# Compressed blocks of an attention layer: hidden products in three single-cycle terms, one kv head on each row half of TensorE

### What does this kernel compute?

```python
# per kv head; x: [blocks, 32, 64], pe: [32, 64], w1: [32, 64, 128], w2: [128, 64]
hidden = gelu(einsum('nlq,lqf->nf', x + pe, w1))   # once for keys, once for values
out = hidden @ w2                                   # 255 blocks a sequence, 63 in the prompt
```

### What does the change do?

Activations and weights of the hidden products are split into a rounded high part and the rest, both `float32r`, and each product becomes three terms (high by high, high by rest, rest by high), each of one pass. Each term is one matmul per kv head: head 0 uses partitions 0 to 63, head 1 uses 64 to 127, and each writes its own PSUM bank. A token's weights are 64 rows, so they are loaded twice, once for each half. ScalarE copies a whole 128 by 512 chunk of transposed rows (high part), VectorE subtracts it from the chunk in PSUM (rest). The high part of the weights takes the place of `hT`, which is stored in DRAM in the S5 phase and read back in the prompt phase. The side work of the previous sequence is spread over the chunks. The diff, cut to its core:

```diff
+TERMS = ((0, 0), (0, 1), (1, 0))
...
+            sp.dma_start(d["hT_kept"], hT[:, :, 0:TOK]).then_inc(kept, 16)
...
-        w1 = sb("w1", [P, 2, LP, CH])
+        CC, RING, AHEAD = LP // 2, 4, 2
+        w1_at = nc.sbuf_base
+        w1 = sb("w1", [P, 2, CL, CH])
+        w1_lo = nc.alloc_sbuf_tensor_at("c_w1_lo", [P, 2, CL, CH], F32R, offset=w1_at)
+        w1_hi = nc.alloc_sbuf_tensor_at("c_w1_hi", [P, 2, CL, CH], F32R, offset=hT_at)
+        w1_parts = (w1_hi, w1_lo)
...
-        x = [sb(f"x{s}", [P, CS * KVW]) for s in range(4)]
-        xT = [sb(f"xT{v}", [P, CS // 2, 2, NCP]) for v in range(2)]
+        x = [sb(f"x{s}", [P, CS, NKV, DH]) for s in range(4)]
+        xT = [[sb(f"xT_{part}{k}", [P, 2 * NCP + 2], F32R) for part in ("hi", "lo")] for k in range(RING)]
...
-        t_ps = [pb(f"t{k}", [P, 4, P]) for k in range(2)]
-        h_ps = [pb(f"h{v}", [P, 512]) for v in range(2)]
-        w2_ps = pb("w2", [P, 512])
...
-                sp.dma_start(w1[:, n, :, :], bass.AP(d[a].tensor, 0, [(CH, P), (P * CH, LP), (1, CH)])).then_inc(w_ld, 16)
+                for h in range(NKV):
+                    sp.dma_start(w1[h * DH:(h + 1) * DH, n, :, :], d[a].rearrange("z l q f -> q (z l) f")).then_inc(w_ld[n], 16)
...
+            def fill(b, v, c):
+
+                rows = rows_in(b)
+                if c == 0:
                     if prompt(b):
                         pe.wait_ge(prompt_ld[v], 16)
                     else:
+                        for i in range(2):
+                            pe.wait_ge(x_ld[2 * v + i], 16 * b + 16)
+                for l in range(2):
+                    for i in range(1 if prompt(b) else 2):
+                        col = l * pitch(b) + i * P
+                        ins = pe.transpose(t_ps[c % AHEAD][:, col:col + rows], x[2 * v + i][0:rows, 2 * c + l, :, :].rearrange("n h c -> n (h c)"),
+                                           ident[0:rows, 0:rows])
                 ins.then_inc(t_done, 1)
+
+            def hidden(b, v, c):
+                n = pitch(b)
+                if first(b) and c == 0:
+                    pe.wait_ge(w_low, v + 1)
+                if c == 0 and not first(b):
                     pe.wait_ge(h_read, 2 * b + v - 1)
+                for l in range(2):
+                    for half in range(2):
+                        for e, (wp, xp) in enumerate(TERMS):
+                            for h in range(NKV):
+                                rows = slice(h * DH, (h + 1) * DH)
+                                ins = pe.matmul(h_ps[v][:, h, 0:n], w1_parts[wp][rows, v, 2 * c + l + CS * half, :],
+                                                xT[c % RING][xp][rows, l * n + half:l * n + half + n],
+                                                start=(c == 0 and l == 0 and half == 0 and e == 0),
+                                                stop=(c == CC - 1 and l == 1 and half == 1 and e == 2))
+                ins.then_inc(used, 1)
...
+                for v in range(2):
+                    for c in range(CC):
+                        pe.wait_ge(x_low, at(b, v, c) + 1)
+                        if ahead(b, v, c, AHEAD) is not None:
+                            fill(*ahead(b, v, c, AHEAD))
+                        if not first(b):
+                            if (v, c) == (0, 4):
+                                grouped(b - 1)
+                            if (v, c) == (0, 6):
+                                values(b - 1)
+                            if (v, c) == (1, 0):
+                                attend(b - 1)
+                            if (v, c) == (1, 2):
+                                spread(b - 1)
+                        if (v, c) == (1, 5):
+                            keys(b)
+                        if (v, c) == (1, 7) and not prompt(b):
+                            scores(b)
+                        hidden(b, v, c)
+
+            pe.wait_ge(k_ld, 64)
+            pe.transpose(s_ps[:, 0:CL], pe_nat[:].rearrange("l v q -> l (v q)"), ident[0:CL, 0:CL]).then_inc(peT_done, 1)
+            pe.wait_ge(peT_set, 1)
+            for v in range(2):
+                pe.wait_ge(w_ld[v], 32)
+            for l in range(CL):
+                for v in range(2):
+                    rows = slice(v * DH, (v + 1) * DH)
+                    ins = pe.matmul((a_ps, s_ps)[v][:, CL:CL + 1], w1[rows, v, l, :], peT[rows, l:l + 1], start=(l == 0), stop=(l == CL - 1))
+            ins.then_inc(hb_done, 1)
+            for c in range(AHEAD):
+                fill(0, 0, c)
+            pe.wait_ge(w2_ld, 32)
+            pe.wait_ge(hb_set, 2)
+            pe.wait_ge(padded, 2 * RING)
...
+            for v in range(2):
+                act.wait_ge(w_ld[v], 32)
+                act.activation(w1_hi[:, v], w1[:, v], ACT.Copy).then_inc(w_high, 1)
...
+            def high(b, v, c):
+                act.wait_ge(t_done, at(b, v, c) + 1)
+                if not (first(b) and v == 0 and c < RING):
+                    act.wait_ge(used, at(b, v, c) - RING + 1)
+                n = 2 * pitch(b)
+                act.activation(xT[c % RING][0][:, 0:n], t_ps[c % AHEAD][:, 0:n], ACT.Copy).then_inc(x_high, 1)
...
+            for v in range(2):
+                dve.wait_ge(w_high, v + 1)
+                dve.wait_ge(hb_done, 1)
+                dve.tensor_tensor(w1_lo[:, v], w1[:, v], w1_hi[:, v].bitcast(F32), ALU.subtract).then_inc(w_low, 1)
...
+            def low(b, v, c):
+                dve.wait_ge(x_high, at(b, v, c) + 1)
+                n = 2 * pitch(b)
+                dve.tensor_tensor(xT[c % RING][1][:, 0:n], t_ps[c % AHEAD][:, 0:n], xT[c % RING][0][:, 0:n].bitcast(F32),
+                                  ALU.subtract).then_inc(x_low, 1)
...
+            sp.dma_start(r["hT"][:, :, 0:TOK], d["hT_kept"]).then_inc(h_ld, 16)
+            sp.wait_ge(h_ld, 16)
```

More of the change, by code:

```diff
@@ L8 @@
 I32 = mybir.dt.int32
+F32R = mybir.dt.float32r
 ALU = mybir.AluOpType
@@ L1194, in phase_compress, with ahead @@
         first = lambda b: isinstance(b, int) and b == 0
-        later = lambda b: not isinstance(b, int) or b >= 2
         prompt = lambda b: isinstance(b, int) and b == PR
+        last = lambda b: isinstance(b, int) and b == PR - 1
+        rows_in = lambda b: SEQ // CS if prompt(b) else P
+        pitch = lambda b: SEQ // CS if prompt(b) else NCP
+        blocks = lambda b: NC_P if prompt(b) else NC_S
+        at = lambda b, v, c: 2 * CC * b + CC * v + c
+        def ahead(b, v, c, n):
+            c += n
+            return (b, v, c) if c < CC else (b, 1, c - CC) if v == 0 else None if prompt(b) else (b + 1, 0, c - CC)
         def sequences(eng, step):
             step(0)
-            step(1)
-            with eng.Fori(2, NB - 1) as b:
+            with eng.Fori(1, NB - 1) as b:
                 step(b)
@@ L1205, in sequences @@
             step(PR)
[L1207 to L1220, removed]
         @block.sync
         def _(sp):
+            sp.dma_start(pe_nat[:, 0, :], d["cmp_pe_k"].rearrange("z l q -> (z l) q")).then_inc(k_ld, 16)
+            sp.dma_start(pe_nat[:, 1, :], d["cmp_pe_v"].rearrange("z l q -> (z l) q")).then_inc(k_ld, 16)
             for n, (a, b) in enumerate((("cmp_wk1", "cmp_wk2"), ("cmp_wv1", "cmp_wv2"))):
-                sp.dma_start(w1[:, n, :, :], bass.AP(d[a].tensor, 0, [(CH, P), (P * CH, LP), (1, CH)])).then_inc(w_ld, 16)
-                sp.dma_start(w2[:, n, :], d[b].rearrange("z f c -> (z f) c")).then_inc(w_ld, 16)
-            sp.dma_start(pe_nat[:, 0, :], d["cmp_pe_k"].rearrange("z (c l) q -> (z c) (l q)", l=2)).then_inc(k_ld, 16)
-            sp.dma_start(pe_nat[:, 1, :], d["cmp_pe_v"].rearrange("z (c l) q -> (z c) (l q)", l=2)).then_inc(k_ld, 16)
+                for h in range(NKV):
+                    sp.dma_start(w1[h * DH:(h + 1) * DH, n, :, :], d[a].rearrange("z l q f -> q (z l) f")).then_inc(w_ld[n], 16)
+                sp.dma_start(w2[:, n, :], d[b].rearrange("z f c -> (z f) c")).then_inc(w2_ld, 16)
             sp.dma_start(gsum[:], d["gsum"]).then_inc(k_ld, 16)
@@ L1247, in _ @@
             pool.dma_start(in_page[:], d["in_page"]).then_inc(pt_ld, 16)
+            for k in range(RING):
+                for part in range(2):
+                    ins = pool.memset(xT[k][part][:, 2 * NCP:2 * NCP + 2].bitcast(F32), 0.0).then_inc(padded, 1)
             pool.wait_ge(pt_ld, 16 * (PAGE // CS + 1))
@@ L1254, in gather @@
                 for s in range(4):
-                    if not first(b):
-                        pool.wait_ge(x_used, 4 * b + s - 3)
+                    if not first(b) and s % 2 == 0:
+                        pool.wait_ge(t_done, at(b, s // 2, CC) - 2 * CC)
                     pool.nop(nofuse=True)
@@ L1289, in fill @@
                     else:
[L1290 to L1296, removed]
-                ins.then_inc(t_done, 1)
@@ L1298, in fill @@
[L1298 to L1306, removed]
-                    pe.wait_ge(h_read, 2 * b + v - 1)
[L1308 to L1319, removed]
+                        for i in range(2):
```

(181 more changed lines are left out.)

91 lines of the change are left out of this document (33 added, 58 removed).

### What did one profiled run look like?

The page is one execution under the profiler, slowest core; times in us unless marked ns, Lnnn a source line. Parts: engine busy times, 40 slices in busy tenths (PEclk is TensorE's granted clock), DMA queues, the critical chain, the costliest instruction groups (busy, mean ns, idle before and its releaser), DMA issues. The chain is left out here.

```text
span 2785.5 us, 37959 instructions
## 1 busy us (share of the span) xinstructions
PE 2454.4 (88%) x14067; PEld 1915.3 (69%) x14067; DVE 1176.9 (42%) x2241; ACT 797.8 (29%) x1624; POOL 175.8 (6%) x250
## 2 busy tenths in 40 slices
PE   4995886999976768999987999989799998999998
PEld 2553664454444436777765888834799998999998
DVE  1452862455554446667643111112321222555554
ACT  1211141444442224444422110001211112444442
POOL 0000321111011100000000000000000000000000
PEclk9997886999988888999898999999899999999999
DMA  5003004323214420000001111032211111212122
GB/s 193 19 0 90 1 2 140 106 92 104 83 63 186 196 110 7 1 2 0 1 16 46 46 46 45 0 121 64 66 57 45 43 40 62 71 38 79 38 78 72
DMA packets 122370, 171.93 MB, mean 62 GB/s; under 512 B 19792, under 2 KB 101424, under 8 KB 113744
## 3 DMA queue, kind: packets, MB, share of 16 engines
q1 hardware_dynamic: 102992, 80.07, 10.0%
q0 software_dynamic: 13952, 85.47, 8.3%
q10 hardware_dynamic: 5312, 4.96, 0.5%
HBM read 155.91 MB, written 18.70 MB: 63 GB/s over the span
## 5 line engine op out<-in xcount | busy, mean ns | idle before, releaser
L1311 PE MATMUL c_h_ps<-c_xT,c_w 128*128 128x510 f32 (+1 forms) x576 | 256.1, 569 | 11.6 <-ACT c_xT L1407 7.5
L2818 DVE TENSOR_TENSOR f_a_lo<-aT,f_a_hi 128x1088 fp32r<-128x1088 f32 x128 | 164.4, 1290 | 117.6 <-ACT f_a_hi L2780 116.7
L2757 PE MATMUL f_ps<-f_a_hi,f_w_hi 128*128 128x384 f32 (+1 forms) x768 | 173.1, 333 | 18.0 <-DVE f_a_lo L2818 10.9
L2780 ACT ACTIVATE f_a_hi<-aT 128x1088 fp32r<-128x1088 f32 x128 | 141.4, 1109 | 137.9 <-PE f_ps L2757 137.9
L2604 PE MATMUL e_ps<-e_h_hi,e_w_hi 128*128 128x384 f32 (+1 forms) x768 | 170.4, 330 | 10.9 <-DVE e_h_lo L2651 10.9
L2757 PE MATMUL f_ps<-f_a_hi,f_w_lo 128*128 128x384 f32 (+1 forms) x768 | 171.1, 331 | 0.0
L2757 PE MATMUL f_ps<-f_a_lo,f_w_hi 128*128 128x384 f32 (+1 forms) x768 | 170.9, 330 | 0.0
L2604 PE MATMUL e_ps<-e_h_lo,e_w_hi 128*128 128x384 f32 (+1 forms) x768 | 170.1, 329 | 0.0
L2604 PE MATMUL e_ps<-e_h_hi,e_w_lo 128*128 128x384 f32 (+1 forms) x768 | 170.1, 329 | 0.0
L2177 ACT ACTIVATE pr_prob<-pr_s_ps,pr_nmax 128x63 f32<-128x63 f32 (+6 forms) x192 | 109.7, 571 | 192.7 <-DVE pr_nmax L2210 183.5
L2641 DVE TENSOR_TENSOR e_w_lo<-aT,e_w_hi 128x1024 fp32r<-128x1024 f32 x32 | 39.2, 1225 | 295.6 <-ACT e_w_hi L2614 295.6
(11 more groups left out here) (440 smaller groups left out, 4156.9 us busy)
## 6 DMA issues: line engine op xcount, KB each, us to landing
aT<-in_w_ffn SPq DMA_DIRECT2D x32, 512.0 KB, 4.1
f_w<-in_w_ffn SPq DMA_DIRECT2D x32, 512.0 KB, 3.5
m_w_g<-in_w_in SPq DMA_DIRECT2D x16, 512.0 KB, 5.1
w_qkv<-in_w_in SPq DMA_DIRECT2D x8, 652.0 KB, 19.2
scratch_x<-o_x POOLq DMA_DIRECT2D x9, 512.0 KB, 4.8
hT<-scratch_x POOLq DMA_DIRECT2D x4, 1152.0 KB, 7.0
xt<-in_x_prompt SPq DMA_DIRECT2D x8, 512.0 KB, 3.7
o_x<-in_x_prompt SPq DMA_DIRECT2D x8, 512.0 KB, 4.1
```

Source lines behind the costliest of these rows:

```text
L1311: ins = pe.matmul(out, w1[:, v, c, :], xT[v][:, c % (LP // 2), :, c // (LP // 2):c // (LP // 2) + m], start=(c == 0), stop=(c == LP - 1))
L2757: ins = pe.matmul(ps[f][:, b, 0:cols], w[m % 2][wp][:, k, f * P:(f + 1) * P], a[n % AB][ap][:, at:at + cols], start=(n == 0 and e == 0), s ...
L2780: copy = lambda out, in_: act.activation(out, in_, ACT.Copy)
L2818: dve.tensor_tensor(a_lo[n % AB][:], aT[:, KC * c + k, :], a_hi[n % AB][:].bitcast(F32), ALU.subtract).then_inc(a_split, 1)
```

### How fast was the old version?

| what | value |
|---|---|
| time, median of 3 | 2780.34 us |
| the profiled execution: its time, its span | 2787.05 us, 2785.5 us |
| PE busy in the span | 2454.4 us (88%) |
| hidden products of the compressed blocks (L1311), PE busy | 256.1 us, 576 instructions |
| stretch 468 to 815 us, PE busy / length | 327.62 / 347 us |
| same stretch, VectorE and ScalarE busy | 177.15 and 138.04 us |
| same stretch, granted TensorE clock | 0.99 |

### What happened to the run time?

The edit cost 1.2% of the run time.

The changed kernel takes 2811.59 us (median of 4 runs, 2811.0 to 2816.26) against 2780.98 us for the kernel before (4 runs, 2777.86 to 2786.72). The ratio is 1.0115, with a 95% interval of 1.010 to 1.0131: about 31 us slower.

A forecast was written before the change was run, and what follows sets the result against it. TensorE, busy 328 of 347 us, was taken to bound the compressed blocks. The terms +3 +17 +13 +4 -10 summed to +27 us; as 144 ns might be too dear, 2798 us was likeliest, range 2755 to 2840.

The forecast's parts named there:

- The prompt's products: Prompt part: 192 pairs, limited by weight loads at about 0.13 us, take 25 us instead of 8, +17.
- A pair at 144 ns: Eight sequences: two overlapping 64-row matmuls, priced from the S5 stage, make 221 us against 218, +3.
- Side work and idle time: Compressed blocks: finer interleaving of side work removes about 10 of the 19 us of idle, -10.
- The steady group of 2.15 us: Old sequences at full clock: four passes of 0.43 us and four transposes taking 0.43 us, repeating every 2.15 us.
- The doubled load: Phase start: weights loaded twice, first load ended 13 us after its first transfer was issued, bias products follow, +13.
- The store of `hT`: S5 phase: the store stands ahead of S5's tables, +4 us.
- Copies and the split of the weights: Vector and scalar copies fit under a chunk of about 2.2 us; splitting weights roughly replaces six further opening fills.
- The strongest rival: Sequences: hidden weight loads, pair 112 ns, 172 us, 46 less, kernel about 2758; faster by over 0.3% given 0.34.

### Why was the prediction right in direction and range, and wrong in most of its terms?

The forecast was 2798 us, 18 us more than before, and the sum behind it 27 us more; measured were 2811.6 us, 31 more. The main cause of the loss: the prompt's hidden products take 32 us more and the phase starts 21 us later (23 of loads, 2 given back), while the eight sequences win only 22. With the prompt's matmuls widened to 256 columns the kernel took 2793.0 us, with the second copy of the weights not loaded 2795.7, and with both 2776.2, level with the kernel before (ratio 0.9989, 0.9978 to 1.0001).

- **The prompt's products: +17 forecast, +32 measured. The step that failed.** The forecast counted 192 pairs limited by weight loads at 0.13 us, all at full clock. At full clock a pair did cost 0.11 us. But 4 us into them the granted clock fell from 1.00 to 0.50 (2.4 to 1.2 GHz) and stayed there for 42 us, though TensorE was busy throughout; half of 42 us is 21 us. With 256 columns instead of 64 the clock stayed at 1.00 and the part took 28.8 us instead of 46.3. The clock was taken as given, though the change filled that part with narrow matmuls, each with its own weight load.
- **A pair at 144 ns: too dear, by a misreading of its rows.** The two row halves do overlap. The price was the mean of a group of four pairs in the S5 phase, 1.16 us at half clock, which holds one turn from whole-array to row-half matmuls and one back. Inside the group the pairs start 0.21 us apart, which is 107 ns at full clock; the ends cost 0.30 us more. In the sequences the trace shows 120 ns, so the 1536 pairs take 184 us and not 221. The turns come on top: between row-half products the four transposes take 0.59 us instead of 0.43, and the first and last pair of a chunk cost about 0.1 us more each. That is 0.35 us a chunk, 45 us in 128 chunks. A chunk takes 2.22 us, by luck close to the 2.16 that the forecast's two errors together had made.
- **Side work and idle time, -10 forecast: too small.** The sequences became 21.8 us shorter. By the distances between the starts of TensorE's matmuls, 16.9 us of it are idle time, which is 0 after. The rest is small: hidden products and transposes together took 285 us and now take 283, side work 27 and now 26. The steady group of 2.15 us was no measure of the whole: 128 of them make 275 us, not 285, as the first 6 us ran at half clock and products next to side work held their place for about 0.5 us instead of 0.43. No run tested the new order by itself.
- **The doubled load, +13 forecast: mis-sized, +23 measured.** The first matmul came 37.2 us after the first transfer instead of 13.9 (the forecast's 13 counts from the second transfer). With the second copy not loaded it came after 16.8. What the forecast left out is the overlap: 4.00 MB moved in 22 us, and then the last 0.25 MB took 12 us beside the 4.11 MB of the first sequence's gathers, which before the change had followed the load. By the estimate of some 10 us for that, the bytes alone come close to the +13. No run held the gathers back, so the share is read from the trace and not shown by an edit.
- **The store of `hT`, +4 forecast: no cost seen.** It landed in 19.2 us, and the phase began at 426.7 us instead of 427.0.
- **Copies and the split of the weights: right.** Vector and scalar work stayed hidden under the chunks, and the first hidden product follows the first matmul after 25.1 us, before the change after 27.5.
- **The strongest rival, weight loads that hide and a pair at 112 ns, 2758 us,** was nearer in its pair price than the forecast itself. It failed by the same missing terms.

The range held the time by luck: the prompt and the load cost 15 and 10 us more than forecast, while the sequences came out 15 us better, the store cost 4 us less, and some 5 us more were saved at the start and the end of the phase.

The pair's price has a floor. In the prompt part, with 64 columns, a pair took 0.11 us at full clock and 0.213 at half, and the weight loads were busy for 39.9 of the 42 us at half clock. With 256 columns and all matmuls on one half, each also took 0.213 us at half clock. So at half clock four times the columns cost nothing more. The Trainium skill, "TensorE: Matmul & The Clock Gate", LDWEIGHTS, gives a load time in ns of the columns divided by 1.2, 107 ns for 128, whatever the rows. By that rule a load of 64 rows is no shorter than one of 128, and a pair can't go below 107 ns; the 0.11 us of the prompt's pairs at full clock agrees.

### What carries over to other kernels?

Cheaper passes are worth little if they are cut so that every matmul needs its own weight load and every few products a turn between whole-array and row-half matmuls: count the pairs of load and matmul, and count the turns by themselves. Here the three cheaper terms moved products and transposes only from 285 to 283 us, and the turns took about 45 us. A price read from a short group holds the group's ends. Look at the smallest instance of a loop that shares the big one's code; here a part of 14 us grew to 46, 42 us of it at half the clock. And when a layout needs data twice, look at who waits for the first use, and at what other transfers start meanwhile: a load that hides in the middle of a phase stands in the open at its start.

### What did the runs show of the hardware that was not expected?

- TensorE can be busy without a gap, by the profile's modelled ends, and be granted half its clock. In the prompt part with 64 columns it was busy 42 of 42 us at 0.50; the same number of matmuls with 256 columns ran at 1.00. With all 64-row matmuls on one half it was busy 400 of 400 us at 0.50, with 256 columns, and the clock, at 0.50 from the phase's start, did not rise. The Trainium skill, "TensorE: Matmul & The Clock Gate", Part 1, has the clock follow how busy the engine has been recently. Taken as the busy time of the trace, that differs from these rows, and the measurement decides: full busy time did not hold the clock in the one case and did not raise it in the other.
- More work was faster: four times the streamed columns in the prompt part took 18.6 us off the kernel.
- The two row halves run as two streams with some lookahead. Matmuls three apart in the program started within 0.01 us of each other, and the order of the heads changed nothing (2812.3 against 2811.6 us). On one half alone they ran one after the other, 0.213 us each at half clock. The Trainium skill, "TensorEngine Tiling (Array Packing)", Key Properties, states that different tiles can load and multiply in parallel; these runs agree.
- A turn between whole-array and row-half matmuls costs time: about 0.35 us for both ways at full clock in a chunk of the changed kernel. In the S5 phase, where both sides are float32, the two ends of a group of four pairs cost 0.30 us at half clock.
